# The last token half of the final quarter: two pieces of 256 columns, and a mean and Newton correction in other operations

## The diff under test

TensorE's last product, `plain(3)` for the second token half, becomes two pieces of 256 columns (`last_cols`), each with 12 matmuls in a bank of its own (banks 6 and 0), so that `plain(2)`'s sum in bank 3 is closed earlier and added to `x` by an operation of its own. VectorE adds each piece and ScalarE squares each piece by itself. The mean of each token half is made in parts: three blocks' squares are summed and scaled first (`sum_most`), and the last block's squares are added by one operation for each part (`add_mean`). Newton's correction (`half_rms`) has one operation ahead of the root's result, the reciprocal, and two operations, where `token_rms` has the reciprocal and four.

```diff
--- before.py
+++ after.py
@@ -37,6 +37,7 @@
 PLAIN_OF = ((0, 0), (1, 0), (0, 1), (1, 1))
 PLAIN_RAW = (0, 1, 0, 0)
 PLAIN_BANK = (0, 2)
+LAST_BANK = (6, 0)


 def item_order():
@@ -122,6 +123,7 @@
         tok = sb("tok", [P, 5, HALVES])
         r_tok = sb("r_tok", [P, HALVES])
         ssq = sb("ssq", [P, HALVES, OUT_BLOCKS])
+        ssq_last = sb("ssq_last", [P, HALVES])
         ps = ctx.enter_context(nc.psum_tensor("ps", [P, 2 * NT, 2 * S], F32))

         u_at = (KT // 2) * (PAD + S)
@@ -209,6 +211,8 @@
         rows_added = sem("rows_added")
         half_done = sem("half_done")
         half_updated = sem("half_updated")
+        tail_ready = sem("tail_ready")
+        half_added = sem("half_added")
         g_loaded = sem("g_loaded")
         x_times_g = sem("x_times_g")
         normed = sem("normed")
@@ -793,6 +797,21 @@
                 pe.wait_ge(folded, fold_count(d, "s5_t1"))
                 term("n3_b22", d, N3, NT, False)

+            def last_cols(e):
+
+                g = ITEM["plain", 3]
+                at = S * e
+                to = ps[:, LAST_BANK[e], 0:S]
+                for k in range(CK):
+                    w = w_hi[:, g % 4, BLOCK_COLS * k + at:BLOCK_COLS * k + at + S]
+                    for part in (0, P):
+                        pe.matmul(to, quads[:, A22, k, part:part + P], w,
+                                  start=k == 0 and part == 0, stop=False)
+                for k in range(CK):
+                    w = w_lo[:, g % 4, BLOCK_COLS * k + at:BLOCK_COLS * k + at + S]
+                    mm = pe.matmul(to, quads[:, A22, k, 0:P], w, start=False, stop=k == CK - 1)
+                mm.then_inc(half_done, 1)
+
             def plain(f, halves, done):

                 g = ITEM["plain", f]
@@ -811,7 +830,7 @@
                     for t in halves:
                         mm = pe.matmul(ps[:, bank + t, :], quads[:, of_half[t], k, 0:P],
                                        weights_of(w_lo, g, k), start=False,
-                                       stop=k2 == 1 and k == CK - 1)
+                                       stop=(k2 == 1 or f == 2 and t == 1) and k == CK - 1)
                 if done:
                     mm.then_inc(chunk_used, 1)
                 return mm
@@ -834,7 +853,10 @@
             term("n3_b22", d, N3, NT, False)
             plain(3, (0,), True)
             term("a22_t4", d, A22, bank_b(d), False)
-            plain(3, (1,), False).then_inc(half_done, 1)
+            pe.wait_ge(folded, fold_count(d - 1, "a22_t4"))
+            last_cols(0)
+            pe.wait_ge(rows_added, 1)
+            last_cols(1)


         @block.scalar
@@ -1190,8 +1212,11 @@
             scale_rows(0)
             act.wait_ge(folded, fold_count(d, "a22_t4"))
             square_half(1, 0, before + 7)
-            act.wait_ge(half_updated, 2)
-            square_half(1, 3, before + 8)
+            for e in range(2):
+                act.wait_ge(half_updated, 2 + e)
+                act.wait_ge(ssq_ready, before + 6 + e)
+                act.activation(junk(e)[:, 0, :], x[:, 1, 3 * BLOCK_COLS + S * e:3 * BLOCK_COLS + S * (e + 1)],
+                               ACT.Square, accum_out=ssq_last[:, e:e + 1]).then_inc(ssq_ready, 1)
             root(3, 1, 2)
             scale_rows(1)
             act.wait_ge(out_by_act, 4)
@@ -1732,9 +1757,45 @@
                 dve.tensor_tensor(out=xt, in0=ps[:, PLAIN_BANK[1] + t, :], in1=xt, op=ALU.add)\
                    .then_inc(half_updated, 1)

-            def half_mean(t, squares):
-                sum_squares(2 + t, t, t + 1, 2 + t, before + squares)
-                token_mean(t, t + 1, tok_sum[:, t:t + 1])
+            def update_last(e):
+                xt = x[:, 1, 3 * BLOCK_COLS + S * e:3 * BLOCK_COLS + S * (e + 1)]
+                dve.wait_ge(half_done, 1 + e)
+                dve.wait_ge(half_added, 1)
+                dve.tensor_tensor(out=xt, in0=ps[:, LAST_BANK[e], 0:S], in1=xt,
+                                  op=ALU.add).then_inc(half_updated, 1)
+
+            tails = [0]
+
+            def tail_step(op):
+                op.then_inc(tail_ready, 1)
+                tails[0] += 1
+                dve.wait_ge(tail_ready, tails[0])
+
+            def sum_most(t, squares):
+
+                dve.wait_ge(ssq_ready, before + squares)
+                tail_step(dve.tensor_reduce(out=tok_sum[:, t:t + 1], in_=ssq[:, t:t + 1, 0:OUT_BLOCKS - 1],
+                                            axis=mybir.AxisListType.X, op=ALU.add))
+                tail_step(dve.tensor_scalar(tok_sum[:, t:t + 1], tok_sum[:, t:t + 1], 1.0 / D, EPS,
+                                            op0=ALU.mult, op1=ALU.add))
+
+            def add_mean(t, to, part, squares):
+                dve.wait_ge(ssq_ready, before + squares)
+                return dve.scalar_tensor_tensor(out=to, in0=part, scalar=1.0 / D, in1=tok_sum[:, t:t + 1],
+                                                op0=ALU.mult, op1=ALU.add)
+
+            def half_rms(t):
+
+                mean, inv, tmp = tok_mean[:, t:t + 1], tok_inv[:, t:t + 1], tok_tmp[:, t:t + 1]
+                half = tok_sum[:, t:t + 1]
+                tail_step(dve.tensor_scalar(half, mean, -0.5, None, op0=ALU.mult))
+                dve.wait_ge(root_ready, 2 + t + 1)
+                tail_step(dve.reciprocal(inv, tok_root[:, t:t + 1]))
+                tail_step(dve.scalar_tensor_tensor(out=tmp, in0=inv, scalar=half, in1=inv,
+                                                   op0=ALU.mult, op1=ALU.mult))
+                dve.scalar_tensor_tensor(out=r_tok[:, t:t + 1], in0=tmp, scalar=1.5, in1=inv,
+                                         op0=ALU.add, op1=ALU.mult).then_inc(r_ready, 1)
+                dve.wait_ge(r_ready, 2 + t + 1)

             def scale(t, j):
                 cols = slice(BLOCK_COLS * j, BLOCK_COLS * (j + 1))
@@ -1742,21 +1803,30 @@
                                          scalar=r_tok[:, t:t + 1], in1=g_row[:, cols],
                                          op0=ALU.mult, op1=ALU.mult).then_inc(out_by_dve, 1)

+            dve.wait_ge(chunk_used, ITEM["plain", 2] + 1)
+            half_x = x[:, 1, 3 * BLOCK_COLS:D]
+            dve.tensor_tensor(out=half_x, in0=ps[:, PLAIN_BANK[1] + 1, :], in1=half_x, op=ALU.add)\
+               .then_inc(half_added, 1)
             dve.wait_ge(chunk_used, ITEM["plain", 3] + 1)
             update(0)
+            sum_most(0, 5)
             dve.wait_ge(g_loaded, 16)
             times_g(1, 0, HALVES, 5)
-            half_mean(0, 6)
+            add_mean(0, tok_mean[:, 0:1], ssq[:, 0, 3:4], 6).then_inc(mean_ready, 1)
+            dve.wait_ge(mean_ready, 3)
             times_g(0, 0, 1, 4)
-            token_rms(2, 0, 1)
+            half_rms(0)
             fold("a22_t4", d, bank_b(d), 1, 0, ALU.add)
             scale(0, 3)
-            dve.wait_ge(half_done, 1)
-            update(1)
+            update_last(0)
+            sum_most(1, 7)
+            update_last(1)
             times_g(0, 1, HALVES, 7)
-            half_mean(1, 8)
+            tail_step(add_mean(1, tok_sum[:, 1:2], ssq_last[:, 0:1], 8))
+            add_mean(1, tok_mean[:, 1:2], ssq_last[:, 1:2], 9).then_inc(mean_ready, 1)
+            dve.wait_ge(mean_ready, 4)
             scale(0, 2)
-            token_rms(3, 1, 2)
+            half_rms(1)
             scale(1, 3)
             scale(1, 2)
```

## What the kernel has to compute

```python
D_MODEL, SEQ, DEPTH, D_FF, EPS = 2048, 256, 1, 8192, 1e-6

def _rmsnorm(x, g):
    xf = x.astype(jnp.float32)
    r = lax.rsqrt(jnp.mean(xf * xf, axis=-1, keepdims=True) + EPS)
    return (xf * r).astype(x.dtype) * g

def reference(x, w_in, conv_w, pool_w, pool_scale, w_out, norm_mix, norm_mlp, w_up, w_down, norm_final):
    for l in range(DEPTH):
        ...
        x = x + jnp.einsum('bse,ed->bsd', y, w_out[l])
        h = _rmsnorm(x, norm_mlp[l])
        u = jax.nn.relu(jnp.einsum('bsd,df->bsf', h, w_up[l]))
        x = x + jnp.einsum('bsf,fd->bsd', u * u, w_down[l])
    return _rmsnorm(x, norm_final)
```

## The kernel as it stood

| | before |
|---|---|
| time, median of 3 (lowest to highest) | 951.35 us (951.21 to 951.40) |
| profiled execution's own time | 951.29 us |
| its span in the profile | 949.4 us |
| PE busy | 939.5 us, 99% |
| DVE busy | 823.8 us, 87% |
| ACT busy | 549.2 us, 58% |
| PE's share of the chain that ended last | 96% |

### One profiled run, no edit

How to read it: one execution, slowest core, us unless ns; L and a number is a source line. 1 busy time by engine, 2 the same in 40 slices (tenths; PEclk the granted TensorE clock), 3 DMA queues, 4 the chain that set the end, 5 groups by cost and what they waited for, 6 DMA issues and landing times.

```text
span 949.4 us, 11999 instructions
## 1 busy us (share of the span) xinstructions
PE 939.5 (99%) x4884; PEld 808.8 (85%) x4884; DVE 823.8 (87%) x647; ACT 549.2 (58%) x445; POOL 132.9 (14%) x77
## 2 busy tenths in 40 slices
PE   9999999999999999999999999999999999999996
PEld 8888888888888888888888888888888888888885
DVE  6697766898766799899899989989998998999897
ACT  7744345655744665575566557556565755656565
POOL 0000000010000203202031220303212020321200
PEclk9999999999999999999999999999999999999999
DMA  9966452899866899898989979998988989899683
GB/s 333 412 230 227 169 202 100 241 279 299 265 232 241 236 309 272 269 282 279 315 250 311 250 272 278 294 320 233 314 245 271 295 283 319 230 319 246 230 228 124
DMA packets 37348, 249.39 MB, mean 263 GB/s; under 512 B 4144, under 2 KB 4272, under 8 KB 7984
## 3 DMA queue, kind: packets, MB, share of 16 engines
q1 hardware_dynamic: 29088, 190.46, 51.4%
q0 software_dynamic: 7776, 56.63, 30.9%
q10 hardware_dynamic: 432, 1.57, 0.4%
HBM read 246.55 MB, written 2.10 MB: 262 GB/s over the span
## 4 chain that ended last, share of the span: by engine, by line
PE 96%; DVE 2%; ACT 1%; issue 0%; DVEq 0%; POOL 0%; ACTq 0%; POOLq 0%
PE ps L513 35%; PE ps L516 18%; PE ps L765 10%; PE ps L763 10%; PE ps L769 10%; PE ps L675 3%; PE ps L681 2%; PE ps L806 2%; PE ps L656 1%; PE ps L654 1%; PE ps L660 1%; PE ps L812 1%; ACT w_hi L849 1%; PE ps L603 1%; DVE w_lo L1207 0%; PE ps L582 0%
## 5 line engine op out<-in xcount | busy, mean ns | idle before, releaser
L1444 DVE TENSOR_TENSOR w_lo<-w_raw,w_hi 128x2048 fp32r<-128x2048 f32 x144 | 382.6, 2660 | 6.8 <-ACT w_hi L960 5.5
L513 PE MATMUL ps<-act_a,w_hi 128*128 128x512 f32 x1536 | 367.3, 390 | 0.2 <-ACT w_hi L849 0.2
L513 PEld LDWEIGHTS ps<-act_a,w_hi 128*128 128x128 f32 x1536 | 285.0, 188 | 57.4 <-ACT w_hi L849 0.4
L960 ACT ACTIVATE w_hi<-w_raw 128x2048 fp32r<-128x2048 f32 x144 | 274.6, 1912 | 72.5 <-PE ps L769 44.3
L516 PEld LDWEIGHTS ps<-act_a,w_lo 128*128 128x128 f32 x1536 | 198.4, 191 | 8.4
L516 PE MATMUL ps<-act_a,w_lo 128*128 128x256 f32 x1536 | 201.3, 283 | 0.0
L765 PE MATMUL ps<-w_hi,act_b 128*128 128x512 f32 x420 | 164.2, 391 | 0.0
L763 PE MATMUL ps<-w_hi,act_b 128*128 128x512 f32 x420 | 164.0, 390 | 0.0
L960 ACT ACTIVATE w_hi<-mix_mem 128x2048 fp32r<-128x2048 f32 x51 | 97.6, 1913 | 104.1 <-PE ps L516 85.9
L1444 DVE TENSOR_TENSOR w_lo<-mix_mem,w_hi 128x2048 fp32r<-128x2048 f32 x51 | 116.8, 2291 | 41.3 <-ACT w_hi L960 40.8
L497 POOL TENSOR_TENSOR mix_mem<-mix_mem,w_raw 128x2048 f32<-128x2048 f32 x15 | 85.8, 5720 | 261.8 <-DMA w_raw<-w_quads 243.6
(11 more groups left out here) (117 smaller groups left out, 578.2 us busy)
## 6 DMA issues: line engine op xcount, KB each, us to landing
w_raw<-w_stream SPq DMA_DIRECT2D x106, 1024.0 KB, 7.4
w_raw<-w_quads SPq DMA_DIRECT2D x49, 1024.0 KB, 7.3
mix_mem<-w_quads POOLq DMA_DIRECT2D x30, 1024.0 KB, 9.8
mix_mem<-w_quads SPq DMA_DIRECT2D x15, 1024.0 KB, 4.9
w_raw<-w_quads POOLq DMA_DIRECT2D x15, 1024.0 KB, 10.5
mix_mem<-w_stream POOLq DMA_DIRECT2D x6, 1024.0 KB, 10.0
w_raw<-w_stream SPq DMA_DIRECT2D x16, 256.0 KB, 7.8
x<-x_rows SPq DMA_DIRECT2D x2, 1024.0 KB, 17.1
```

The costliest lines, as they stand in the source:

```text
L513: return pe.matmul(ps[:, bank, :], weights_hi, act, start=first, stop=False)
L960: act.activation(w_hi[:, g % 4, :], raw, ACT.Copy).then_inc(hi_ready, inc)
L1444: dve.tensor_tensor(out=w_lo[:, g % 4, :], in0=raw, in1=w_hi[:, g % 4, :].bitcast(F32), op=ALU.subtract).then_inc(lo_ready, inc)
```

## Measured

About level: a run takes 0.13% more time than it did.

| | before | after |
|---|---|---|
| median (lowest to highest, 22 executions each) | 951.25 us (950.92 to 952.28) | 952.37 us (951.85 to 953.63) |
| ratio to before, 95% interval | | 1.0013 (1.0007 to 1.0019) |
| profiled execution's own time | 951.29 us | 953.63 us |
| its span | 949.4 us | 951.7 us |

What follows compares the result with a forecast made beforehand. VectorE, as full as TensorE in the last 15 us, was taken to bound the end: first half's scale 0.7 us later, last scale near 945.1 instead of 943.95 us, sum +1.1 us; 952.4 us, between 951.4 and 953.2 us.

Steps and rivals of the forecast that it cites:

- what the change would save with VectorE free: After the last matmul: add and square halved (about 0.3 and 0.25 us), one mean operation and one Newton step dropped; some 1 us.
- VectorE has about 0.1 us to spare ahead of its second update: Last quarter, kernel before: VectorE reaches the second update at 940.78 us, when the last matmul ends, about 0.1 us to spare.
- The early add and the partial mean, less the shorter mean and Newton: First half's scale: add 0.60 us and two steps 0.38 us, less 0.27 us; ready 0.7 us later than 939.14 us.
- ScalarE's scales and square move along by as much: ScalarE scales two blocks and squares another, ending at 942.0 us instead of 941.29 us; VectorE waits before the second piece's add.
- 0.35, 0.60, 0.4, 0.7 and 0.57 us: VectorE from 942.4 us: half add, product with g, two mean steps, another block's scale, three more steps; to near 945.1 us.
- Short matmuls take half as long as long ones: TensorE's last product: matmuls of 256 columns take 0.11 us each, so TensorE ends as before.
- the 953.5 us: Strongest way to slower: 256-column matmuls as long as 512 (0.22 us), TensorE about 2.7 us later; slower had chance 0.08.
- the mean operation put down as dropped: Behind the last matmul: one mean operation fewer on VectorE, with steps 0.19 us apart, counted in the some 1 us.

## Looking back

### Why the prediction was right, and where it was not

The prediction was 952.4 us, between 951.4 and 953.2 us, and most likely within 0.2% of before; the kernel took 952.37 us, 1.12 us above the 951.25 us of before. The mechanism was the one that the runs show; a side step, what the change would save with VectorE free, was wrong in size.

The main cause: the change puts more work on VectorE in a place where VectorE has only some 0.2 us to spare, and holds the second piece's add behind a square of ScalarE. Take as a measure the stretch from VectorE's first operation behind its last split of weights to the second token half's first scale: 8.36 us before, 9.52 us after. With the early add of the earlier product's sum taken off VectorE it was 8.91 us; with the sum of the three earlier blocks' squares moved behind the second piece's add, 9.18 us; with both, 8.59 us. So 0.93 us of the 1.16 us come from these two, some 0.61 us from the early add and 0.34 us from the order. The early add alone, put into the kernel before, made the stretch 8.76 us and the time 951.74 us beside 951.20 us. The stretches are from one trace of each kernel. The times of these four kernels, 952.05, 952.13, 951.60 and 951.74 us, all lie above 951.20 us, but no interval of theirs excludes it, so the shares rest on the traces.

Step by step:

- *VectorE has about 0.1 us to spare ahead of its second update, and TensorE sets that update.* Right. With a product of 1.14 us left out of the kernel before, the second update still began 4.99 us into the stretch, behind TensorE's last matmul, and the stretch stayed at 8.35 us. Conversely 0.60 us more work came through as 0.40 us, so the spare time was nearer 0.2 us.
- *The early add and the partial mean, less the shorter mean and Newton, make the first half's scale factor 0.7 us later.* Right: it was begun 4.14 us into the stretch, where it had been 3.35 us, 0.79 us later. The early add and the partial mean took the 0.60 and 0.37 us that they were put at; the shorter mean and Newton gave back 0.20 us, not 0.27 us, as one of the new three-operand steps takes 0.22 us where the old steps took 0.16 us.
- *ScalarE's scales and square move along by as much, and VectorE waits for that square ahead of the second piece.* Right. The square ended 6.29 us into the stretch, 5.50 us before; VectorE stood idle for 0.30 us, and the second piece's add began 6.70 us into the stretch, 1.6 us behind the last matmul (forecast: 6.6 us).
- *From that add on 0.35, 0.60, 0.4, 0.7 and 0.57 us, which put the last scale's start near 945.1 us instead of 943.95 us.* Right in size, though 943.95 us is where the last step of the second half's scale factor began in the kernel before, and the scale itself began at 944.15 us. The five terms took 0.34, 0.60, 0.38, 0.67 and 0.63 us, 2.62 us from the second piece's add (943.67 us) to that last step (946.29 us), which is what the five forecasts add up to: the last term was short by 0.06 us, for the three-operand step, and the others made up for it. The step began 9.32 us into the stretch, 8.16 us before; the forecast terms from 942.4 us on reach 945.0 us and not 945.1 us, 9.2 us into it. The scale began 9.52 us into it, 8.36 us before. With the stores behind it unchanged (5.25 us before, 5.21 us after), this makes 1.16 us where the sum had 1.1 us.
- *Short matmuls take half as long as long ones, so TensorE ends as before.* Nearly: eight of them took 0.96 us (940.48 to 941.44 us), 0.12 us each, and TensorE's matmuls filled 5.11 us of the stretch where they had filled 4.95 us. It didn't matter, as VectorE came 1.6 us later. Where 12 more of the long matmuls were made short and the early add was dropped, the stretch became shorter. Matmuls of 256 columns as slow as those of 512, and with them the 953.5 us, did not come.
- *With VectorE free, the shorter steps would save some 1 us.* Wrong in size. From the last add to the second half's first scale it was 3.37 us before (940.78 to 944.15 us) and 2.82 us after (943.67 to 946.49 us): 0.55 us less. The half add gave 0.27 us of it and the half square 0.27 us, near the 0.3 and 0.25 us that they were put at. The square's share was the part of ScalarE's square of 512 columns that had stuck out behind VectorE's product with g. The term that failed is the mean operation put down as dropped, 0.19 us: behind the second piece the mean was still two steps, and they took 0.11 us more than before (0.38 against 0.27 us). The change also makes VectorE wait for its own mean there, ahead of the next scale; no run takes that wait away. Newton's correction became 0.13 us shorter, not 0.19 us. The 952.4 us doesn't rest on this step, as its sum counts both mean steps. And the saving didn't come by freeing VectorE ahead: without the early add and without a product of 1.14 us, the stretch was 8.39 us, still not below the 8.36 us of before; VectorE then waited for ScalarE's squares, 0.64 and 0.30 us.

So the sum is: 0.55 us gained behind the last add, and the last add 1.71 us later (6.70 us into the stretch, where it had been 4.99 us). That is 1.16 us.

What is left when both costs are undone, 0.23 us, is read from that kernel's trace alone. The first piece's add began where the one add had begun (5.00 us against 4.99 us). From there to the second half's first scale it took 3.59 us, where the kernel before took 3.37 us. The mean lost the most: its four small steps took 0.76 us (942.13 to 942.89 us), the two of before 0.27 us (942.26 to 942.53 us). The two adds took 0.72 us up to the product with g, the one add 0.61 us. Against these, VectorE no longer waited for the square behind that product (0.26 us), and Newton's correction was 0.13 us shorter. So the number of small steps, which the runs above rule out as the main cause, is the largest part of this rest.

An add of 256 columns took VectorE 0.34 us from start to start, and one of 512 columns 0.60 us, so cutting it in two cost 0.08 us by itself. The Trainium skill, "Perfetto Trace Analysis", section "Optimizing Scalar/DVE Operations", puts the overhead of one VectorE instruction at about 60 ns with its data in SBUF and 125 ns in PSUM, and says that larger operations help where the engine is saturated, while broken-up ones help an engine that isn't saturated but makes others wait. The trace agrees: VectorE was busy for 8.70 of the 9.52 us after the change, the mean in four steps cost 0.49 us more than in two, and the 0.08 us of the pair, which read PSUM and `x` in SBUF, lie between the two figures. No run here made the pieces with the mean of before, or with VectorE wholly at leisure, so what the pieces would be worth then stays open.

### What to carry to other kernels

Before a step is split to start it sooner, look at whether the engine that takes it over stands idle at that place. Here the first piece was summed by TensorE 1.3 us sooner than the whole had been (3.67 us into the stretch against 4.96 us), and VectorE began to add it 0.6 us later (5.61 us against 4.99 us). Count a saving only for the part that nothing else hides: the square of 512 columns held VectorE for 0.27 us behind its product with g, and a shorter square can't give more than that. And an operation that waits for another engine doesn't belong between two that could go at once on an engine that works in order: moving the partial sum from between the two piece adds to behind them made the stretch 0.34 us shorter. Count the small dependent steps too, here 0.19 us each from start to start.

### What the runs showed that was not expected

A `scalar_tensor_tensor` over one column took 0.22 us where its scalar is a column of its own and both inputs are the same column, while the other small operations of VectorE took 0.14 to 0.16 us, the other `scalar_tensor_tensor` with constant scalars among them; no run separates the two differences. Matmuls of 256 columns ran at 0.12 us each, a little over half of the 0.227 us of those of 512 (eight in 1.82 us, 937.86 to 939.68 us in the kernel before).
